# Eight-core Hymba and PEER block: local window products of the second chunk right behind the first scores, first expert rows from an 8 by 8 table, x joined in PSUM, and a last norm shared by two engines

### What does this kernel compute?

```python
def _rmsnorm(x, g):
    xf = x.astype(jnp.float32)
    y = xf * lax.rsqrt(jnp.mean(xf * xf, axis=-1, keepdims=True) + RMS_EPS)
    return (y * g.astype(jnp.float32)).astype(x.dtype)

def _peer(h, wq, subkeys, u, v):
    ...
    q = (ht @ wq).reshape(T, PEER_HEADS, PEER_DKEY)
    s1 = jnp.einsum('thd,hnd->thn', q[..., :PEER_HALF], subkeys[:, 0])
    s2 = jnp.einsum('thd,hnd->thn', q[..., PEER_HALF:], subkeys[:, 1])
    v1, i1 = lax.top_k(s1, PEER_TOPK)
    v2, i2 = lax.top_k(s2, PEER_TOPK)
    cand = (v1[..., :, None] + v2[..., None, :]).reshape(T, PEER_HEADS, PEER_TOPK * PEER_TOPK)
    sc, ci = lax.top_k(cand, PEER_TOPK)
    e1 = jnp.take_along_axis(i1, ci // PEER_TOPK, axis=-1)
    e2 = jnp.take_along_axis(i2, ci % PEER_TOPK, axis=-1)
    idx = e1 * PEER_NKEYS + e2
    gates = jax.nn.softmax(sc.astype(jnp.float32), axis=-1)
    ...
        act = jax.nn.gelu(jnp.einsum('td,thkd->thk', xb, u[ib]).astype(jnp.float32), approximate=False)
        a = (act * gb).astype(xb.dtype)
        return jnp.einsum('thk,thkd->td', a, v[ib])

def reference(...):
        ...
        mixed = jnp.concatenate([hg_out, sw_out], axis=-1)
        x = x + mixed @ w_out[l]
        x = x + _peer(_rmsnorm(x, norm2_g[l]), peer_wq[l], peer_subkeys[l], peer_u[l], peer_v[l])
    return _rmsnorm(x, final_norm_g)
```

### Which lines change?

TensorE's program has `window_projected(1)` between the first scores and the queries of the second unit. `h2` gets memory of its own, so ScalarE fills it ahead of the third unit's queries; the key table takes part of the third query weight's memory, its last four matrices are loaded later, and two of the six diagonal buffers go. `choose_first` finds the best eight sums in a table of 8 by 8 in place of 16 by 16. For the second chunk, TensorE adds x into the accumulator in PSUM ahead of the last slots, the squares are taken from PSUM, and VectorE and ScalarE each scale one half and the two halves are stored by two queues.

```diff
...
 RING = 7
-DIAGS = 6
+DIAGS = 4

...
         ez, rz, ff, acc, ffo, kk, vp, kd = (gates_mem[:, n * HW:(n + 1) * HW] for n in range(DC))
-        local_mem = sb("local_mem", [P, D + 5 * HW + 2 * (LEVELS + 1) * T])
-        kdo, vo = (local_mem[:, D + n * HW:D + (n + 1) * HW] for n in range(2))
-        qT, kT, qb, attn = (local_mem[:, D + 2 * HW + n * HG * T:D + 2 * HW + (n + 1) * HG * T].rearrange("p (h t) -> p h t", h=HG) for n in range(4))
-        swq, kvn_mem = (local_mem[:, D + 4 * HW + n * 2 * P:D + 4 * HW + (n + 1) * 2 * P] for n in range(2))
+        keys_early = 3 * 4 * NKEYS
+        local_mem = sb("local_mem", [P, keys_early + DC * HW])
+        skT = local_mem[:, 0:4 * 4 * NKEYS].rearrange("p (n k) -> p n k", k=NKEYS)
+        own_mem = local_mem[:, 4 * 4 * NKEYS:]
+        kdo, vo = (own_mem[:, n * HW:(n + 1) * HW] for n in range(2))
+        qT, kT, qb, attn = (own_mem[:, 2 * HW + n * HG * T:2 * HW + (n + 1) * HG * T].rearrange("p (h t) -> p h t", h=HG) for n in range(4))
+        swq, kvn_mem = (own_mem[:, 4 * HW + n * 2 * P:4 * HW + (n + 1) * 2 * P] for n in range(2))
         kvn = kvn_mem.rearrange("p (n d) -> p n d", n=2)
-        dec, pick = (local_mem[:, D + 5 * HW + n * (LEVELS + 1) * T:D + 5 * HW + (n + 1) * (LEVELS + 1) * T].rearrange("p (n t) -> p n t", t=T) for n in range(2))
+        dec, pick = (own_mem[:, 5 * HW + n * (LEVELS + 1) * T:5 * HW + (n + 1) * (LEVELS + 1) * T].rearrange("p (n t) -> p n t", t=T) for n in range(2))
         ke = pick[:, 0:LEVELS]
...
         mix_hg = qn[:].rearrange("p n (k t) -> p (n k) t", t=T)
-        skT = sb("skT", [P, 2 * PH, NKEYS])
-        h2_a = local_mem[:, 0:D]
+        h2_a = sb("h2", [P, D])
         diag = sb("diag", [P, DIAGS, T])
         cand = sb("cand", [P, TOPK, TOPK])
+        cand8 = diag[:, DIAGS - 1].rearrange("p (m n) -> p m n", m=8)
         rest = sb("rest", [P, 2, TOPK * TOPK])
...
         wq_a = wq_a_mem[:].rearrange("p (c n) -> p c n", c=DC)
-        wq_b, wq_c = (m[:, 0:DC * HW].rearrange("p (c n) -> p c n", c=DC) for m in (gates_mem, local_mem))
+        wq_b, wq_c = (m.rearrange("p (c n) -> p c n", c=DC) for m in (gates_mem[:], local_mem[:, keys_early:]))
         wq_of = [wq_a, wq_b, wq_c, w_gate, w_gate, wzi[:, 0], wzi[:, 1], w_gate]
...
         xs = [xs_a[:], rz]
-        h2 = [h2_a, x2[:, 0].rearrange("p c t -> p (c t)")]
+        h2 = [h2_a[:], x2[:, 0].rearrange("p c t -> p (c t)")]
         gf = ez
...
         L = {n: sem(n) for n in ("g1_in wz0_in wz1_in wz2_in wz3_in wi0_in wi1_in wi2_in wi3_in lb_in q_in gate_in swq_in swkv_in tables_in sink_in alibi_in "
-                                 "wout_in dup_in g2_in xs_in gf_in iota_in sk_in out_sem").split()}
+                                 "wout_in dup_in g2_in xs_in gf_in iota_in sk_in sk3_in out_sem").split()}
         x_in = [sem(f"x_in{n}") for n in range(BLOCKS)]
...
                                  "O osq oms ors on ON mixhg y x1 xsq xpr xms xrs xroot XT hT q_ps qn qT_ps qnT s_ps ss_sb "
-                                 "H2 h2 sx gx rows gates dot diag vd xf fin").split()}
+                                 "H2 h2 sx gx rows gates dot diag vd xf fin fin_b").split()}
         act_steps, dve_steps = sem("act_steps"), sem("dve_steps")
...
             load(iota[:], a["c_iota"], L["iota_in"])
-            load(skT[:], a["subkeysT"], L["sk_in"])
+            load(skT[:, 0:12], a["subkeysT"][:, 0:12], L["sk_in"])
             sp.wait_ge(S["ss"], BLOCKS)
             load(wout[:], a["w_out"], L["wout_in"])
-            queries_in(2, 0, 2)
+            queries_in(2, 0, 1)
             sp.wait_ge(S["i"], 3)
...
             sp.wait_ge(S["kdv"], 1)
-            queries_in(2, 2, DC)
+            queries_in(2, 1, DC)
             sp.wait_ge(S["part"], 2)
...
             load(st[:], a["alibi"][1], L["alibi_in"])
+            sp.wait_ge(S["q_ps"], 3)
+            load(skT[:, 12:16], a["subkeysT"][:, 12:16], L["sk3_in"])
             sp.wait_ge(S["i"], 5)
...
             queries_in(7)
-            for g in range(2):
-                for half in range(2):
-                    sp.wait_ge(S["fin"], 1 + g)
-                    sp.dma_start(a["out"][g * T:(g + 1) * T, half * HW:(half + 1) * HW], xs[g][half * T:(half + 1) * T, :]).then_inc(L["out_sem"], 16)
+            sp.wait_ge(S["fin"], 1)
+            for half in range(2):
+                sp.dma_start(a["out"][0:T, half * HW:(half + 1) * HW], xs[0][half * T:(half + 1) * T, :]).then_inc(L["out_sem"], 16)
+            sp.wait_ge(S["fin"], 2)
+            sp.wait_ge(S["fin_b"], 1)
+            sp.dma_start(a["out"][T:, 0:HW], xs[1][0:T, :]).then_inc(L["out_sem"], 16)
             sp.wait_ge(L["out_sem"], 64)
...
                 dve.sem_inc(S["xms"], 1)
-                if k in (0, 3):
-                    dve.wait_ge(S["xrs"], k // 3 + 1)
+                if k == 0:
+                    dve.wait_ge(S["xrs"], 1)
                     inverse_root(nc, s, root, mean, tmp)
...

-            def last_x(g):
-                dve.wait_ge(S["vd"], NHK // 2 * (g + 1))
-                v.tensor_tensor(xs[g], xs[g], bank(B_ACC[g]), ALU.add).then_inc(S["xf"], 1)
-
-            def finish(g):
-                inverse_norm(2 + g, B_ACC[g])
-                if g == 0:
-                    dve.wait_ge(L["gf_in"], 16)
-                v.scalar_tensor_tensor(xs[g], xs[g], xstat[:, 1, 2 + g:3 + g], gf, ALU.mult, ALU.mult).then_inc(S["fin"], 1)
+            def first_chunk_x():
+                dve.wait_ge(S["vd"], NHK // 2)
+                v.tensor_tensor(xs[0], xs[0], bank(B_ACC[0]), ALU.add).then_inc(S["xf"], 1)
+
+            def first_chunk_finish():
+                inverse_norm(2, B_ACC[0])
+                dve.wait_ge(L["gf_in"], 16)
+                v.scalar_tensor_tensor(xs[0], xs[0], xstat[:, 1, 2:3], gf, ALU.mult, ALU.mult).then_inc(S["fin"], 1)
+
+            def second_chunk_finish():
+
+                dve.wait_ge(S["xsq"], 4)
+                v.tensor_tensor(xs[1], bank(B_ACC[1]), gf, ALU.mult)
+                mean, root, tmp = (xstat[:, m, 3:4] for m in range(3))
+                dve.wait_ge(S["xpr"], 4)
+                s.step(v.tensor_scalar(mean, bank(B_Y[1])[:, 0:1], 1.0 / D, EPS, ALU.mult, ALU.add))
+                dve.sem_inc(S["xms"], 1)
+                dve.wait_ge(S["xrs"], 2)
+                inverse_root(nc, s, root, mean, tmp)
+                dve.sem_inc(S["xroot"], 1)
+                v.tensor_scalar(xs[1][:, 0:HW // 2], xs[1][:, 0:HW // 2], root, None, ALU.mult).then_inc(S["fin"], 1)

...
                 v.tensor_copy(lead_row[:], lead[:, 2:3]).then_inc(S["rows"], 1)
+                first_of = cand8.rearrange("p m n -> p (m n)")
+                s.step(v.tensor_tensor(cand8, v12[:, 0, 0:8].unsqueeze(2).broadcast_to([P, 8, 8]),
+                                       v12[:, 1, 0:8].unsqueeze(1).broadcast_to([P, 8, 8]), ALU.add))
+                s.step(v.max(best[:, 0:8], first_of))
+                v.tensor_copy(i12f[:, :, 0:8], i12[:, :, 0:8])
+                s.step(v.max_index(besti[:, 0:8], best[:, 0:8], first_of))
+                v.tensor_scalar(c12[:, 0, 0:8], besti[:, 0:8], 3, None, ALU.logical_shift_right)
+                s.step(v.tensor_scalar(c12[:, 1, 0:8], besti[:, 0:8], 7, None, ALU.bitwise_and))
+                s.step(v.tensor_copy(c12f[:, :, 0:8], c12[:, :, 0:8]))
+                of8 = onehot[:, :, 0:8, 0:8]
+                s.step(v.tensor_tensor(of8, c12f[:, :, 0:8].unsqueeze(3).broadcast_to([P, 2, 8, 8]),
+                                       iota[:, 0:8].unsqueeze(1).unsqueeze(1).broadcast_to([P, 2, 8, 8]), ALU.is_equal))
+                s.step(v.tensor_tensor(of8, of8, i12f[:, :, 0:8].unsqueeze(2).broadcast_to([P, 2, 8, 8]), ALU.mult))
+                s.step(v.reduce_sum(e12[:, :, 0:8], of8, AX_X))
+                locate(0, 0, 8, 5)
                 s.until([s.mark(v.match_replace(rest[:, n, 0:NKEYS], vals[:, 0:8], src, NEG)) for n, (src, vals, _) in enumerate(keys)][-1])
-                for n in range(2, 6):
+                for n in (2, 3):
                     choose(0, n)
-                sums_of = cand[:].rearrange("p m n -> p (m n)")
-                s.step(v.max_index(besti[:, 0:8], best[:, 0:8], sums_of))
-                for n in range(6):
-                    locate(0, 0, 8, n)
-                s.step(v.match_replace(rest[:, 0, :], best[:, 0:8], sums_of, NEG))
+                v.tensor_copy(i12f[:], i12[:])
+                v.match_replace(cand[:].rearrange("p m n -> p (m n)")[:, 0:64], best[:, 0:8], first_of, NEG)
+                sums = rest[:, 0, :].rearrange("p (m n) -> p m n", m=TOPK)
+                s.step(v.tensor_tensor(sums, v12[:, 0, :].unsqueeze(2).broadcast_to([P, TOPK, TOPK]),
+                                       v12[:, 1, :].unsqueeze(1).broadcast_to([P, TOPK, TOPK]), ALU.add))
+                s.step(v.tensor_copy(sums[:, 0:8, 0:8], cand[:].rearrange("p m n -> p (m n)")[:, 0:64].rearrange("p (m n) -> p m n", m=8)))
                 for n in (7, 8):
...
```

(66 more changed lines are left out.)

### Where does the old version spend its time?

One profiled execution on the slowest core, in us unless ns is written; L12 is line 12 of the kernel. 1 busy time (PEld: TensorE's weight loads), 2 busy tenths in 40 slices (PEclk: granted clock), 3 DMA queues, 4 the chain that ended last, 5 costly groups with the idle time before them and its releaser, 6 DMA issues.

```text
span 582.5 us, 5613 instructions; the slowest of 8 cores (574.7 to 582.5 us)
## 1 busy us (share of the span) xinstructions
PE 448.8 (77%) x1798; PEld 166.5 (29%) x1798; DVE 345.2 (59%) x829; ACT 223.2 (38%) x589; POOL 151.4 (26%) x139
## 2 busy tenths in 40 slices
PE   3979999999797989988898793856746675566674
PEld 1433545446532334332324240310211130001111
DVE  0184267447649569877884587377456547644344
ACT  0224533113335654556565142533232422422223
POOL 0100111010422234333334142333343333323320
PEclk9988999999999899998899796755695586555568
DMA  8999991346799899999999999999999999999993
GB/s 235 317 321 315 309 348 66 126 163 236 269 324 332 268 321 337 331 336 326 328 342 352 336 340 328 326 349 339 338 337 339 328 345 340 345 339 331 335 348 130
DMA packets 26956, 177.29 MB, mean 304 GB/s; under 512 B 3952, under 2 KB 3952, under 8 KB 9136
## 3 DMA queue, kind: packets, MB, share of 16 engines
q0 software_dynamic: 18720, 134.23, 68.0%
q1 hardware_dynamic: 8208, 42.72, 21.9%
HBM read 176.41 MB, written 0.52 MB: 304 GB/s over the span
## 4 chain that ended last, share of the span: by engine, by line
DMA 38%; PE 32%; DVE 14%; ACT 10%; issue 3%; SPq 1%; POOL 0%; DVEq 0%; ACTq 0%; POOLq 0%
DMA pool<-peer_uv,rows 32%; PE ps L1533 9%; PE ps L1253 5%; PE ps L1493 4%; PE ps L1266 4%; DVE pool L687 4%; DMA lb<-hg_lb_logits 3%; DMA xblk<-xT 3%; PE ps L1465 2%; ACT diag L1057 1%; SPq L253 1%; ACT L1051 1%; ACT L1060 1%; ACT wts L1054 1%; PE ps L1280 1%
## 5 line engine op out<-in xcount | busy, mean ns | idle before, releaser
L1533 PE MATMUL ps<-pool,diag 128*64 128x512 f32 x360 | 128.3, 799 | 64.8 <-ACT diag L1057 64.6
L366 POOL DMA_INDIRECT pool<-peer_uv,rows x90 | 96.7, 1075 | 178.0 <-PE ps L1533 168.7
L1051 ACT ACTIVATE dots<-dots 128x1 f32<-128x1 f32 x128 | 25.8, 201 | 181.1 <-DVE pool L687 123.6
L687 DVE SCALAR_TENSOR_TENSOR pool<-pool,xblk 128x1024 f32<-128x1024 f32 x45 | 55.1, 1225 | 63.6 <-DMA pool<-peer_uv,rows 63.6
L1533 PE MATMUL ps<-wq_a,diag 128*64 128x512 f32 x152 | 56.5, 835 | 39.5 <-ACT diag L1057 39.3
L1253 PE MATMUL ps<-wzi,xblk 128*128 128x512 f32 x128 | 66.4, 661 | 11.5 <-DMA wzi<-w_z 10.1
L1533 PEld LDWEIGHTS ps<-pool,diag 128*64 128x64 f32 x360 | 22.7, 164 | 153.3 <-ACT diag L1057 139.9
L687 DVE SCALAR_TENSOR_TENSOR pool<-pool,local_mem 128x1024 f32<-128x1024 f32 x45 | 54.7, 1224 | 18.2 <-DMA pool<-peer_uv,rows 17.3
L366 POOL DMA_INDIRECT wq_a<-peer_uv,rows x35 | 39.7, 1133 | 96.9 <-PE ps L1533 83.8
L1266 PE MATMUL ps<-wzi,xblk 128*128 128x512 f32 x128 | 61.7, 618 | 0.0
L1057 ACT ACTIVATE diag<-tables,wts 128x64 f32<-128x64 f32 x128 | 44.5, 348 | 4.2
(11 more groups left out here) (251 smaller groups left out, 555.9 us busy)
## 6 DMA issues: line engine op xcount, KB each, us to landing
xblk<-xT SPq DMA_DIRECT2D x8, 512.0 KB, 7.9
wout<-x SPq DMA_DIRECT2D x8, 512.0 KB, 29.3
wout<-w_out SPq DMA_DIRECT2D x1, 4096.0 KB, 21.7
pool<-w_query SPq DMA_DIRECT2D x2, 2048.0 KB, 10.9
wzi<-w_query SPq DMA_DIRECT2D x2, 2048.0 KB, 15.0
wzi<-w_z SPq DMA_DIRECT2D x4, 512.0 KB, 9.9
wzi<-w_i SPq DMA_DIRECT2D x4, 512.0 KB, 15.3
pool<-w_q SPq DMA_DIRECT2D x1, 2048.0 KB, 26.4
```

Source lines behind the costliest of these rows:

```text
L366: pool.indirect_dma_start(rings[s % RING], None, a["peer_uv"], bass.IndirectOffsetOnAxis(ap=at, axis=0)).then_inc(uv_in[s % RING], 16)
L687: v.scalar_tensor_tensor(u[n % RING], u[n % RING], 1.0, h2[g], ALU.mult, ALU.mult, accum_out=dots[:, n:n + 1]).then_inc(S["dot"], 1)
L1051: s.step(f(dots[:, n:n + 1], dots[:, n:n + 1], ACT.Gelu))
L1533: done = mm(bank(B_ACC[g])[half * T:(half + 1) * T], diag[:, n % DIAGS], vr[n % RING][:, half * HW:(half + 1) * HW], start=(m == 0), stop= ...
```

### How fast was the old version?

| | |
|---|---|
| median of 3 runs | 584.83 us (584.72 to 586.01) |
| the profiled execution | 584.34 us; span of its slowest core 582.5 us |
| busy TensorE / VectorE / ScalarE / GpSimd | 77% / 59% / 38% / 26% of the span |
| HBM | 177 MB moved, 304 GB/s over the span |
| gathers | 18720 packets, 134.23 MB on queue q0 |

### Faster or slower?

Run time went down by 0.62%.

Over 20 runs of each, the changed kernel takes 582.8 us (median), the kernel before 586.26 us in the same sets of runs. The ratio is 0.9938, 95% interval 0.9921 to 0.9956: 3.6 us less, between 2.6 and 4.6 us. The profiled execution of the changed kernel took 585.46 us, one of its longer ones, so its stages are compared with those of before, and not its whole time.

A forecast was written before the change was run, and what follows sets the result against it. Transfers were taken to bound the time behind 205 us, with TensorE's products limiting the start's gain: 584.8 - 3.5 (start) + 0.5 (diagonal buffers) - 1.2 (end) = 580.6 us, with 8 chances in 10 between 577.0 and 584.0 us.

The forecast's parts named there:

- the start's part: Between 146 and 205 us: earlier gathers and products were counted as 3.5 us saved, before 0.5 us charged for fewer diagonal buffers.
- the four diagonals: Between 190 and 205 us: four diagonal buffers in place of six may cost up to 1 us, counted as 0.5 us.
- The end of the time is set by the transfers: Behind 205 us transfers are nine tenths busy, so only idle transfer time saved ahead and time behind the last product count.
- the tail: Behind the last product: x's addition leaves the chain, scaling is halved, two queues issue the output; 1.2 us saved.
- 5 to 6 us to win: At the start, gathers 1 to 6 following each other without a hole would be worth 5 to 6 us to the transfers.
- the early local products: Second chunk's local window products, put behind the first scores, end near 145 us, so the fifth gather, issued at 155.2, needn't wait.
- the short table: The list of the first eight rows, ready at 145.5 us, needs only small tables and should come 3 us sooner.
- The step that missed: From 146 to 160 us TensorE idles only 3.15 us and its work isn't reduced, so products come about 3 us sooner.
- a longer hole from 190 to 205 us: What the transfers gain beyond TensorE's products is returned there, as gather 7 onwards waits for products; 3.5 us counted as kept.
- the forecast 0.9 us: At the end: x's addition leaves the chain (0.7 us), the last multiplication is halved (0.35), less 0.15 for a VectorE product.
- ScalarE's half of the last scaling: At the end, the last multiplication of 0.75 us is halved between two engines, counted as 0.35 us saved.
- The two queues: At the end, two queues issue the output side by side, counted as 0.3 us saved.

### Why the prediction came near, and which step missed

The forecast was a gain of 4.2 us (584.8 to 580.6 us); measured was 3.6 us (2.6 to 4.6 us), 582.8 against 586.26 us. The direction and the size held. The account of where the start's part comes from held only in half, so that its size came out (3.0 us forecast with the four diagonals counted, 2.6 us measured without the end) is in part luck.

**The end of the time is set by the transfers, so what counts is idle transfer time ahead of 205 us and the tail.** On the first chip this fits. In the 120 us behind the first gather the transfers idle 6.8 us before and 3.5 us after, means of eight cores, where the forecast had 5 to 6 us to win for them. Those 3.3 us and the 1.0 us of the tail add up to 4.3 us, somewhat more than the measured 3.6 us. With TensorE at 0.81, on slower chips, the idle time saved can promise far more than the times show: the changed kernel with the long table put back saves 5.7 to 7.5 us of it, and with the tail gained 3.0 us (1.1 to 4.9 us).

**The main cause of the gain is less idle transfer time at the start, and half of that was not named.** The forecast credited its 3.5 us to the early local products and the short table. On cores granted 1.00 the transfers idle 6.8 us in the kernel before and 5.1 us in the changed kernel with the local products late again and the long table, so 1.7 of the 3.3 us are there without both. What is left in that kernel is a new order in ScalarE's program and the normed rows' own memory. The two named parts together bring the other 1.6 us, to 3.5 us. These are single traces from different chips, so the halves are rough.

**The step that missed took TensorE's idle time as a bound and did not ask what it waited for.** The forecast said that the products can come only about 3 us sooner, as TensorE idles 3.15 us. It waited for ScalarE. In the kernel before, the first slot's diagonal stands in ScalarE's program behind the scaling of the window products, and behind that comes a table load of 1.28 us, so TensorE had nothing to do from 154.9 to 158.1 us. The change puts that slot ahead of the scaling. The kernel before with this one call moved and nothing else takes 0.9971 (0.9950 to 0.9992) of its time, 1.7 us less; with one piece of the gate products moved as well it takes 0.9983 (0.9963 to 1.0002), 1.0 us less. So the call is worth 1 to 2 us of the 3.6 us. TensorE's idle time there falls from 3.15 us to nothing, and the thirteenth gather leaves 30.9 us behind the first in place of 35.3 us, though the transfers' idle time falls only from 6.8 to 5.8 us.

**The wait cost more than its length.** The forecast had the products come about 3 us sooner. With the call moved they come 4.4 us sooner. Behind the 3.15 us of idleness the granted clock was 0.50 (1.2 GHz) on core 0 from 160 to 163 us, and four gate products took 3.37 us there; without the idleness the clock stayed at 1.00 and the products took 1.88 us. Six of the eight cores show such a fall. The other two idled as long and kept 1.00, and their thirteenth gather leaves 33.8 and 33.9 us behind the first, that of the six 35.4 to 36.8 us. The Trainium skill, "TensorE: Matmul & The Clock Gate", Part 1, has a gate that passes half the clock when the engine has not been busy. With that rule the trace of the six cores agrees, 0.50 behind the wait and 1.00 without it; on the other two it did not come to that.

**The early local products and the short table.** They do what was forecast of the gathers: the second leaves 2.7 us behind the first (5.5 before), the fifth 6.4 us (14.9 before). Their worth in time is not resolved. On a chip whose TensorE mostly ran at 0.81, the changed kernel had a ratio of 0.9884, with both put back 0.9923, with the long table alone put back 0.9950; each interval is 0.3 to 0.5% to either side. So most of the gain stays without both there. On the first chip what is left of 3.6 us after the tail (1.0 us) and the moved call (1 to 2 us) is 1 to 2 us, for them and for the rest of the start.

**Where their gain was to be given back.** The forecast had it returned as a longer hole from 190 to 205 us. As a mean the hole did not grow: 1.4 us before, 1.0 us after. But it shrinks to 0.2 us in the kernel before with the one call moved, and to 0 to 0.3 us on four cores of the changed kernel. The other four have 0.8 to 3.5 us. On these ScalarE starts a copy 3 to 4 us late at 147 to 154 us and TensorE's products have gaps, and the eighth gather leaves 18.8 to 21.2 us behind the first, where the cores without it have 16.7 to 17.0 us. Over the 120 us the four idle 4.4 us and the others 2.6 us. So, as far as one trace shows, part of the gain is lost, by a stall that the forecast did not have.

**Four diagonals in place of six** were charged 0.5 us. The kernel before with four alone measured 0.9993 (0.9946 to 1.0040), and its transfers idle no longer than those of a kernel with six (13.5 against 15.3 us, all cores at 0.81). The term does not show in the idle time; in time it is below what the runs resolve.

**The tail was forecast at 1.2 us and is 1.0 us**, nearly the same on every core (7.41 to 7.48 us from the last product to the end before, 6.41 to 6.56 us after). The kernel before with the new end alone has 6.38 to 6.53 us. The issue of the store comes 0.82 us sooner (4.22 to 3.40 us behind the last product) against the forecast 0.9 us; ScalarE's half of the last scaling takes 0.51 us, and not half of 0.75 us. The two queues give 0.1 to 0.2 us in place of 0.3 us.

### What carries over to other kernels?

When an engine on the path idles, read what released it and move that instruction in its own engine's program before moving any work of the idle engine: here one call in another engine's order brought 1 to 2 of 3.6 us. Count what an idle stretch of TensorE does to its clock behind it, from the products' durations on either side. And compare a gather stream from its own first gather, by idle transfer time on cores at the same granted clock. It tells small differences apart that ratios with intervals of 0.3 to 0.5% do not, but it is no price: where both were measured, 1 us of it went with 0.3 to 1.7 us of time, the tail not counted.

### What did the runs show of the hardware that was not expected?

- Cores of one chip, running the same program, were granted different TensorE clocks for the whole mixer: in the kernel with both parts put back, cores 2 to 5 had 1.00 and a span of 577.2 to 579.5 us, the other four 0.81 and 591.5 to 597.0 us.
- A stall of ScalarE and TensorE like that at 147 to 154 us showed in all four traces of kernels with the early local products, on two to four of the eight cores, and in none of the seven traces with the products late. It made the eighth gather 2 to 4 us late. With the early products six gathers are issued within 9 us of the first, or 12 us with the long table. The Trainium skill, "Runtime: NRT & Kernel Launch", section "Instruction fetch mechanics", says that an engine's sequencer loads its next page of instructions by a transfer queue of its own. The trace has such a transfer on core 1 between 152 and 153 us, just ahead of ScalarE's start at 154.11 us, but on core 4 one between 148 and 149 us, behind the same copy. So it is not shown that the loading waits behind the gathers, and no run tried it.
- The changed kernel gained 7 us (0.9884, 4.2 to 9.7 us) on a chip where most cores had 0.81, and 3.6 us (0.9938, 2.6 to 4.6 us) on the first, where they had 1.00. The intervals overlap, so the times do not show that it gains more at the lower clock. The idle time of the transfers points that way: it falls from 13.5 or 15.3 us to 7.6 us at 0.81, and from 6.8 to 3.5 us at 1.00.
